# A decoder layer on Trainium2: conditioning with column tiles that hands its tiles to the delta stage

### Which function is being tuned?

```python
def reference(x, c, ada_w, ada_b, ...):
    cond = jax.nn.silu(c)
    mod = (cond @ ada_w[0] + ada_b[0])[:, None, :]           # 1024 -> 6 * 1024
    sh1, sc1, gt1, sh2, sc2, gt2 = jnp.split(mod, 6, axis=-1)
    hm = x * (1.0 + sc1) + sh1
    y = gdn_mixer(hm, ...)                                   # w_in, conv, gated delta rule, w_out
    x = layer_norm(alpha * x + (1.0 + gt1) * y, ln1_g[0], ln1_b[0])
    hf = x * (1.0 + sc2) + sh2
    y = hier_moe(hf, ...)                                    # 32 experts, top 2 in one of 4 groups
    return layer_norm(alpha * x + (1.0 + gt2) * y, ln2_g[0], ln2_b[0])

def gdn_mixer(h, w_in, conv_w, a_log, dt_bias, norm_g, w_out):
    qkv, z, a, b = jnp.split(h @ w_in, ...)                  # 4 * 1024 columns and 16 for a, b
    qkv = jax.nn.silu(causal_dwconv(qkv, conv_w))            # 8 heads of 128 each for q, k, v
    beta = sigmoid(b)
    g = -exp(a_log) * softplus(a + dt_bias)
    o = chunk_gated_delta_rule(l2norm(q), l2norm(k), v, g, beta)
    o = rms_norm(o) * norm_g * silu(z)
    return o @ w_out
```

### What does the change do?

Conditioning takes parts 0 and 1 only. Each is now made in four column tiles of 256 columns, written to partitions 0, 32, 64 and 96 (`tile_position`), from `ada_w` loaded in halves. The product for `a` and `b` uses plain float32 operands in four column tiles, whose sums are gathered with `pick`. The quarters go in the order 3, 2, 1, 0; quarters 3 to 1 go to HBM, quarter 0 stays in SBUF and is split there. The weights of heads 0 and 1 are loaded and split in conditioning, and the K and Q projections of item 0 are made there. Gate scalars, convolution taps, quarter 0, the split weights and two PSUM banks are handed over in SBUF and PSUM. Parts 2 to 5 are loaded near the end of the delta stage and made in column tiles in and behind its last item. In the expert stage the down remainders no longer wait for the last up remainder.

```diff
-def conditioning_phase(nc, c, x, ada_w, ada_b, w_in, a_log, dt_bias, mod_rows, hm_rows, gate_scalars, cum_rows):
+STRIPS = 4
+CW = D // STRIPS
+HALF = KT // 2
+ADA = 4
+ORDER = (3, 2, 1, 0)
+PRIME = 2
+SPLIT_PIECES = 4
+PK = KT // SPLIT_PIECES
+K_SLOT, Q_SLOT, V_SLOT, Z_SLOT = range(4)
+W_IN_PART = (1, 0, 2, 3)
...
+class Handed:
...
+        self.conv_all = sb("conv_all", [P, H, 3, TAPS])
+        self.scal_all = sb("scal_all", [P, ITEMS, NSC, QT])
+        self.cond = sb("cond", [P, KT])
+        self.w_raw = [sb(f"w_raw{i}", [P, PK, 4, P]) for i in range(2)]
+        with ExitStack() as first:
+            early = lambda name, shape: first.enter_context(nc.sbuf_tensor(f"first_{name}", shape, F32))
+            self.raw_hm = [early(f"raw_hm{i}", [P, KT, QW]) for i in range(2)]
+            self.ada = [early(f"ada{i}", [P, HALF, D]) for i in range(2)]
+            self.x_tok = [early(f"x_tok{i}", [P, QT, D]) for i in range(NQ)]
+        self.hm = sb("hm", [P, 2, 2, KT, QW], F32R)
+        self.w_hi, self.w_lo = [], []
+        for i in range(2):
+            self.w_hi.append(sb(f"w_hi{i}", [P, KT, 4, P], F32R))
+            self.w_lo.append(sb(f"w_lo{i}", [P, KT, 4, P], F32R))
+        self.pa = [ctx.enter_context(nc.psum_tensor(f"handed_pa{i}", [P, QW], F32)) for i in range(2)]
...
+def conditioning_phase(nc, handed, c, x, ada_w, ada_b, w_in, conv_w, a_log, dt_bias, hm_rows, cum_rows):
...
+            def load_ada(n):
+                j, b = divmod(n, 2)
+                sp.dma_start(ada[n][:], ada_v[:, b * HALF:(b + 1) * HALF, j * D:(j + 1) * D]).then_inc(ada_loaded[n], 16)
+
+            def load_w(n):
+                i, j = divmod(n, SPLIT_PIECES)
+                if n >= 2:
+                    sp.wait_ge(w_hi_made[n % 2], n // 2)
+                    sp.wait_ge(w_lo_made[n % 2], n // 2)
+                for s in range(4):
+                    sp.dma_start(w_raw[n % 2][:, :, s, :],
+                                 w_cols[:, j * PK:(j + 1) * PK, i * P + W_IN_PART[s] * D:(i + 1) * P + W_IN_PART[s] * D]).then_inc(w_loaded[n % 2], 16)
+
+            for n in range(ADA):
+                load_ada(n)
+            sp.wait_ge(cleared, 1)
+            for t in range(STRIPS):
+                sp.dma_start(mod[32 * t:32 * t + 1], ada_b.rearrange("a (j t n) -> a j t n", j=6, t=STRIPS)[:, 0:2, t]).then_inc(bias_loaded, 16)
+            for r in range(NQ):
+                if r == NQ - 1:
+                    load_w(0)
+                    load_w(1)
+                sp.dma_start(x_tok[r][:], x_v[ORDER[r]]).then_inc(x_loaded[r], 16)
+            for n in range(2, 2 * SPLIT_PIECES):
+                load_w(n)
...
+            def split_low(n):
+                i, j = divmod(n, SPLIT_PIECES)
+                part = slice(j * PK, (j + 1) * PK)
+                if j == 0:
+
+                    pool.wait_ge(x_transposed, KT * (2 * i + 2))
+                pool.wait_ge(w_hi_made[n % 2], n // 2 + 1)
+                nc.gpsimd.tensor_tensor(w_lo[i][:, part].rearrange("p k c n -> p (k c n)"),
+                                        w_raw[n % 2][:].rearrange("p k c n -> p (k c n)"),
+                                        w_hi[i][:, part].bitcast(F32).rearrange("p k c n -> p (k c n)"),
+                                        ALU.subtract).then_inc(w_lo_made[n % 2], 1)
+
...
+            for n in range(SPLIT_PIECES):
+                split_low(n)
+            pool.wait_ge(ab_t_done, NQ)
+            for k in range(KT):
+                pool.wait_ge(hm_hi, k + 1)
+                nc.gpsimd.tensor_tensor(hm[:, 0, 1, k, :], raw_hm[1][:, k, :], hm[:, 0, 0, k, :].bitcast(F32),
+                                        ALU.subtract).then_inc(hm_lo, 1)
+            for n in range(SPLIT_PIECES, 2 * SPLIT_PIECES):
+                split_low(n)
...
+            with nc.allow_non_contiguous_dma(reason="one value on each partition"):
+                for s in range(3):
+                    for j in range(TAPS):
+                        act.dma_start(conv_all[:, :, s, j],
+                                      conv_w[j, W_IN_PART[s] * D:(W_IN_PART[s] + 1) * D].rearrange("(h p) -> p h", p=P)).then_inc(conv_loaded, 16)
...
+            def split_high(n):
+                i, j = divmod(n, SPLIT_PIECES)
+                if j == 0:
+
+                    act.wait_ge(x_transposed, KT * (2 * i + 1))
+                act.wait_ge(w_loaded[n % 2], 64 * (n // 2 + 1))
+                nc.scalar.activation(w_hi[i][:, j * PK:(j + 1) * PK].rearrange("p k c n -> p (k c n)"),
+                                     w_raw[n % 2][:].rearrange("p k c n -> p (k c n)"), ACT.Copy).then_inc(w_hi_made[n % 2], 1)
...
+            def modulate(r):
+                for k in range(KT):
+                    n = KT * r + k
+                    act.wait_ge(x_transposed, n + 1)
+                    if r >= 2 and k == 0:
+
+                        act.wait_ge(ab_t_done, r - 1)
+                    if r >= 2 and k % QT == 0:
+                        act.wait_ge(hm_stored[r - 2][k // QT], 16)
+                    nc.scalar.activation(raw_hm[r % 2][:, k, :], pa[n % 2][:], ACT.Identity,
+                                         bias=shift_col[:, k:k + 1], scale=scale_col[:, k:k + 1]).then_inc(x_mod, 1)
+                    if r < NQ - 1 and k % QT == QT - 1:
+                        b = k // QT
+                        act.wait_ge(x_mod, n + 1)
+                        act.dma_start(hm_rows[ORDER[r], :, b * QT:(b + 1) * QT], raw_hm[r % 2][:, b * QT:(b + 1) * QT]).then_inc(hm_stored[r][b], 16)
+
             act.wait_ge(cols_saved, 2)
-            for q in range(NQ):
-                for k in range(KT):
-                    n = KT * q + k
-                    act.wait_ge(x_transposed, n + 1)
-                    if q >= 1:
-
-                        act.wait_ge(hm_lo, n - KT + 1)
-                        if k % QT == 0:
-                            act.wait_ge(hm_stored[k // QT], 16 * q)
-                    nc.scalar.activation(hm_f[:, k, :], p_x[:, n % 2, :], ACT.Identity,
-                                         bias=shift_col[:, k:k + 1], scale=scale_col[:, k:k + 1]).then_inc(x_mod, 1)
+            for r in range(NQ - 1):
+                modulate(r)
+            split_high(0)
+            split_high(1)
+            modulate(NQ - 1)
+            split_high(2)
...
-SPLIT_PIECES = 4
-PK = KT // SPLIT_PIECES
+        @block.tensor
+        def _(pe):
+            def part(j):
+                for b in range(2):
+                    n = 2 * j + b
+                    pe.wait_ge(ada_loaded[n], 16)
+                    for i in range(HALF):
+                        k = b * HALF + i
+                        for t in range(STRIPS):
+                            last = nc.tensor.matmul(p_mod[j][32 * t:32 * t + 1, 0:CW], cond[:, k:k + 1],
+                                                    ada[n][:, i, t * CW:(t + 1) * CW],
+                                                    start=(k == 0), stop=(k == KT - 1), tile_position=(0, 32 * t))
+                    last.then_inc(half_done, 1)
...
+
+            def alpha_beta(r):
+
+                pe.wait_ge(x_mod, KT * (r + 1))
+                if r == 0:
+                    pe.wait_ge(cleared, 4)
+                    pe.wait_ge(wab_loaded, 16)
+                else:
+                    pe.wait_ge(ab_t_saved, r)
+                for b in range(2):
+                    for t in range(STRIPS):
+                        k = 2 * t + b
+                        last = nc.tensor.matmul(p_ab_t[32 * t:32 * t + 2 * H, :], wab[:, k, :], raw_hm[r % 2][:, k, :],
+                                                start=(b == 0), stop=(b == 1), tile_position=(0, 32 * t))
+                last.then_inc(ab_t_done, 1)
...
+            def project(s, first, end):
+
+                for k in range(first, end):
+                    for part, (w, a) in enumerate(((w_hi, 0), (w_hi, 1), (w_lo, 0))):
+                        if k == 0 and part == 0:
+                            pe.wait_ge(x_mod, KT * NQ)
+                            for b in range(2):
+                                pe.wait_ge(w_hi_made[b], SPLIT_PIECES // 2)
+                                pe.wait_ge(w_lo_made[b], SPLIT_PIECES // 2)
+                        if part == 0:
+                            pe.wait_ge(hm_hi, k + 1)
+                        if part == 1:
+                            pe.wait_ge(hm_lo, k + 1)
+                        last = nc.tensor.matmul(pa[s][:], w[0][:, k, s, :], hm[:, 0, a, k, :],
+                                                start=(k == 0 and part == 0), stop=(k == KT - 1 and part == 2))
...
+            for r in range(1, NQ):
+                turn(r)
+                alpha_beta(r - 1)
+                gather_strips(r - 1)
+            alpha_beta(NQ - 1)
+            gather_strips(NQ - 1)
+            project(K_SLOT, 0, 6)
...
+            project(K_SLOT, 6, KT)
+            project(Q_SLOT, 0, 3)
+            pe.wait_ge(cum_lined, NQ)
```

(129 more changed lines are left out.)

313 lines of the change are left out of this document (133 added, 180 removed).

### What did one profiled run look like?

The page is one execution under the profiler, slowest core; times in us unless marked ns, Lnnn a source line. Parts: engine busy times, 40 slices in busy tenths (PEclk is TensorE's granted clock), DMA queues, the critical chain, the costliest instruction groups (busy, mean ns, idle before and its releaser), DMA issues. The chain is left out here.

```text
span 3145.5 us, 49904 instructions
## 1 busy us (share of the span) xinstructions
PE 2718.0 (86%) x15325; PEld 2271.7 (72%) x15326; DVE 1950.3 (62%) x3438; ACT 1136.8 (36%) x2072; POOL 914.4 (29%) x866
## 2 busy tenths in 40 slices
PE   7937999999999999999999699819999999999900
PEld 2326888888888888888888588618888888888700
DVE  1426777666666666766766587765447664555447
ACT  0223343333332332333332211116447664556312
POOL 0024333111110110111111155515235544444357
PEclk9978999999999999999999799859999999999955
DMA  8544434431332322313321344339568887887766
GB/s 331 205 98 177 158 110 152 171 141 71 119 121 92 119 99 87 118 65 121 118 75 57 109 141 154 123 120 366 193 246 320 334 331 283 291 309 273 274 234 213
DMA packets 223336, 559.96 MB, mean 178 GB/s; under 512 B 32038, under 2 KB 81318, under 8 KB 213414
## 3 DMA queue, kind: packets, MB, share of 16 engines
q1 hardware_dynamic: 201832, 479.98, 42.0%
q0 software_dynamic: 11808, 43.00, 4.1%
q10 hardware_dynamic: 9504, 34.61, 2.7%
HBM read 446.65 MB, written 110.88 MB: 177 GB/s over the span
## 5 line engine op out<-in xcount | busy, mean ns | idle before, releaser
L1115 PE MATMUL delta_pa<-delta_hm,delta_w_hi 128*128 (+1 forms) x2048 | 771.1, 421 | 64.7 <-POOL delta_w_lo L660 34.4
L1115 PEld LDWEIGHTS delta_pa<-delta_hm,delta_w_hi 128*128 128x128 f32 x2048 | 377.8, 191 | 116.6 <-issue 65.7
L1115 PE MATMUL delta_pa<-delta_hm,delta_w_lo 128*128 (+1 forms) x1024 | 411.7, 402 | 0.0
L1941 POOL TENSOR_TENSOR expert_down_lo<-expert_raw,expert_down_hi 128x1024 fp32r<-128x1024 f32 x128 | 303.1, 2403 | 242.6 <-DVE expert_up_lo L2034 233.7
L2034 DVE TENSOR_TENSOR expert_up_lo<-expert_raw,expert_up_hi 128x1024 fp32r<-128x1024 f32 x256 | 315.8, 1303 | 13.8 <-ACT expert_up_hi L1977 12.9
L795 ACT ACTIVATE delta_inv_t<-delta_b 128x256 f32<-128x256 f32 x384 | 147.7, 385 | 487.0 <-PE delta_b L1183 429.9
L1977 ACT CAST expert_up_hi<-expert_raw 128x1024 fp32r<-128x1024 f32 x256 | 246.8, 1063 | 52.7 <-DMA expert_raw<-in_w_up 52.7
L1140 PE MATMUL delta_b<-delta_inv,delta_lower 128*128 128x128 f32 x1536 | 238.9, 278 | 16.9 <-DVE delta_v_beta L961 15.6
L1140 PEld LDWEIGHTS delta_b<-delta_inv,delta_lower 128*128 128x128 f32 x1536 | 214.7, 192 | 42.9 <-DVE delta_inv L926 27.6
L889 DVE SCALAR_TENSOR_TENSOR delta_conv_acc<-delta_conv_in,delta_conv_w_item,delta_conv_acc 128x512 f32<-128x512 f32 x288 | 225.5, 783 | 2.5
L699 POOL TENSOR_TENSOR delta_o_s<-delta_o_s,delta_o_sum 128x4 f32<-128x4 f32 x32 | 16.0, 501 | 707.9 <-DVE delta_o_sum L1069 707.9
(11 more groups left out here) (328 smaller groups left out, 5830.3 us busy)
## 6 DMA issues: line engine op xcount, KB each, us to landing
expert_raw<-in_w_gate SPq DMA_DIRECT2D x128, 512.0 KB, 6.9
expert_raw<-in_w_up SPq DMA_DIRECT2D x128, 512.0 KB, 8.3
expert_raw<-in_w_down SPq DMA_DIRECT2D x64, 1024.0 KB, 7.6
delta_w_hi<-w_split SPq DMA_DIRECT2D x24, 2048.0 KB, 8.7
delta_w_lo<-w_split SPq DMA_DIRECT2D x24, 2048.0 KB, 14.0
y_rows<-expert_y_out ACTq DMA_DIRECT2D x50, 512.0 KB, 6.9
cond_ada<-in_ada_w SPq DMA_DIRECT2D x6, 4096.0 KB, 13.9
delta_w_raw<-in_w_in SPq DMA_DIRECT2D x128, 128.0 KB, 2.9
```

Of the source, the lines that this page charges most:

```text
L1115: last = nc.tensor.matmul(pa[c % 2][:], w[par][:, k, c, :], x, start=(k == 0 and part == 0), stop=(k == KT - 1 and part == 2))
L1941: nc.gpsimd.tensor_tensor(lo, raw[i][:, j, :], hi.bitcast(F32), ALU.subtract).then_inc(lo_made[i], 1)
```

### What were the times without the change?

| | us |
|---|---|
| measured time, median of 3 | 3147.69 (3146.43 to 3149.13) |
| the profiled execution, its own time | 3147.16 |
| its span in the profile | 3145.5 |
| first matmul of conditioning | 14.71 |
| last instruction of conditioning on VectorE | 172.89 |
| first operation of the delta stage (GpSimd) | 176.46 |
| first projection in the delta stage | 206.19 |
| last output tile of the delta stage on VectorE | 1777.99 |
| first matmul of mixer output | 1791.80 |

### What happened to the run time?

The kernel now needs 2.7% less time.

The changed kernel takes 3060.51 us (3058.72 to 3061.64, 4 runs) against 3147.06 us (3143.25 to 3149.13) for the kernel before: a ratio of 0.9726, 95% interval 0.9709 to 0.9743. That is faster by 86.6 us. The forecast was 3030 us, and its range of 3012 to 3056 misses the measured time by 4.5 us.

A forecast was written before the change was run, and what follows sets the result against it. The prediction took the kernel as bound first by transfers and TensorE's modulation parts, then by a serial handover. From 3148 us it took 71 for conditioning and 50 for the delta stage, added 3 at its end: 3030 us, range 3012 to 3056.

The forecast's parts named there:

- The delta stage's start: Delta stage ahead of item 0: only memsets, masks and projections V and Z left, some 20 us instead of 70, gain 50.
- The end of conditioning: Conditioning: ends at 102 us instead of 173, a gain of 71 us.
- 73 us of transfers: Conditioning: about 8 MB of ada_w, 8 of x, 4 of w_in and 6 of stores at 354 GB/s.
- some more for the tiny packets: Conditioning: the taps' tiny packets add some transfer time beyond 73 us; no size given.
- What the four parts cost before: Conditioning before the change: each part holds TensorE for 13.89 us, and four of the six leave.
- Column tiles: Modulation parts: if four column tiles run side by side, a part costs TensorE 3.5 us instead of 13.89.
- The rival, in which they run one after another: Column tiles run serially: four parts at the end, two ahead cost 10.4 us more each; slower kernel 0.02.
- The end of the delta stage: Behind the last item: the last part and its store add about 3 us.
- The expert stage: Expert stage: TensorE waited 6.2 us in 800 for up remainders; the freed order is worth nothing within 5 us.
- The rival, in which GpSimd's earlier work slows VectorE's up remainders: Expert stage: up remainders slow by 2 us in each of 32 experts, 64 us; slower kernel 0.02.

### Why was the prediction wrong?

**The main cause of the gain.** The kernel became faster by 86.6 us, ratio 0.9726 (0.9709 to 0.9743), because item 0 of the delta stage (the first of its 32 pieces of work, counted from the VectorE operation that waits for the masks) starts at 155.25 us instead of 246.31. The larger share is the hand-over, the tiles that conditioning leaves in SBUF and PSUM for the delta stage. From the first operation of the delta stage to item 0 it took 69.9 us before and takes 20.2 after, since quarter 0, the split weights of two heads, taps, gate scalars and the K and Q projections are there when the stage starts. That these 49.7 us come from the hand-over is read from the two traces; no run undid it by itself. The share of the four modulation parts that left conditioning was measured: with parts 2 to 5 left out of the kernel before, item 0 started 28.3 us sooner. The remaining 13 us of the 91.1 are what is left when both are subtracted, and no run splits them. At the end of the delta stage 6.4 us are given back.

**The delta stage's start: right.** Forecast were some 20 us from the stage's first operation to item 0, bounded by the masks on GpSimd. Measured are 20.2 us, and the VectorE operation that marks item 0 waits for the masks (16.68 us).

**The end of conditioning: wrong, and with it the sum.** The prediction gave this stage a gain of 71 us, with item 0 at 125 us; measured are 41.4 and 155.25. It took 73 us of transfers for the bound, with the modulation of the last quarter, GpSimd's weight pieces and the remainders of quarter 0 one after another behind them. The modulation of the last quarter starts at 84.5 us, 11.5 late, and from there to the delta stage's first operation it takes 50.6 us instead of some 33 (102 less 73, and an estimate of 3.6 for the passage between the stages, from the 172.89 to 176.46 us of the kernel before). Three things were missing:

1. ScalarE's program issues twelve transfers of the convolution taps ahead of its first modulation. They occupy it from 4.79 to 56.74 us, while shift and scale lie ready from 34.8 us and TensorE idles 21.34 us. The prediction counted the small packets as a load on the transfers ("some more for the tiny packets") and not as time of the engine that issues them. With the taps issued by SyncE behind the last load of x, the kernel took 3041.5 us, 19.0 less, and item 0 started 16.6 us sooner. This is the largest part of the miss. The modulation of the last quarter then started at 66.2 us, so the transfers did not have to hold it until 73.
2. Quarter 0's roundings were given to VectorE ahead of its last alpha-beta copy and the gate chain (the row of small operations that makes the gate scalars), and they run beside GpSimd's remainders. The same cast of 128x512 takes 0.42 us alone and 1.43 here, 11.47 us for eight. With them on ScalarE the kernel took 3053.8 us, 6.7 less, and item 0 started 7.1 us sooner. The prediction followed GpSimd's pieces (2.36 us each) through the end of conditioning and left VectorE's queue out.
3. The gate chain itself has no term in the sum, though it ended conditioning in the kernel before, where it took 11.1 us (15.3 now). ScalarE rounds the last four weight pieces in it and behind it, and GpSimd idles 4.92 and 7.12 us waiting for them. The first of the two waits went away with the roundings on ScalarE; the second stood at 7.12 and 7.13 us with either edit alone and at 5.88 with both. No run took the weight pieces out from behind the chain, so its price is read from the traces.

With the taps and the roundings both moved, item 0 started at 134.24 us, 9 us from the forecast, and the kernel took 3039.3 us. So the two edits together bring back 21.0 of the 30.3 us. They do not add up as separate delays: beside the first edit the second is worth some 2 us (2.2 us of time, within the intervals, and 1.8 us of the trace). The remaining 9 us lie in the end of conditioning too: the modulation of the last quarter started at 63.6 us there, and the delta stage's first operation still came 50.5 us later. In that trace the weight loads stand behind the taps on SyncE until 71.80 us, and ScalarE waits 6.50 us for the third piece; and the gate chain takes 25.0 us, with seven of its 128x128 operations at 1.2 to 2.5 us where they take 0.2 to 0.3 otherwise. What each of these costs was not tried.

**What the four parts cost before: less than their time on TensorE.** The prediction names 13.89 us of TensorE for each of the four parts that leave, 55.6 in all, but its sum does not use that price. Leaving them out freed 28.3 us at item 0. TensorE then waited 16.5 us for VectorE's splits, which it did not before; the rest of the difference is not accounted for.

**Column tiles: right.** Forecast were 3.5 us for a part if the four tiles run side by side; measured are 3.63 instead of 13.89, 3.8 times as fast. The rival, in which they run one after another and cost 10.4 us more each, did not come true. The Trainium skill, page "TensorE: Matmul & The Clock Gate", section "Packing small matmuls — row/col tiling", says that matmuls in different 32-wide tiles of the array run concurrently and gives 2.38 times for three column tiles; the trace agrees with the first and shows a larger factor for four. They matter at one place: with all tiles on one output row, mixer output started 40.3 us later, and item 0 at the same time.

**The end of the delta stage: the right mechanism, too small.** Forecast were 3 us behind the last item. From the last output tile on VectorE to the first operation of mixer output it took 4.5 us before and takes 9.8 after, 5.3 more: the last part ends at 1691.6 us, and four stores of modulation rows follow that the next stage waits for. From item 0 to the first operation of mixer output it is 6.4 us more (1542.6 against 1536.2). Another 3.2 us are longer in mixer output, for which no cause was found; the same stretch took 263.3 to 265.1 us in the runs with the changed delta stage and 262.0 before.

**The expert stage: 0.8 us beyond its bound.** The prediction let the freed down remainders be worth nothing within 5 us. Experts to combine took 5.8 us less (902.2 against 908.0); with the wait put back TensorE waited 6.2 us for up remainders instead of 1.0, and the kernel took 3065.6 us against 3060.5, with overlapping intervals. The rival, in which GpSimd's earlier work slows VectorE's up remainders by 2 us in each expert, did not come true: eight pieces of 1367 ns in an expert against 1303 before make 0.5 us, and with only the taps or only the roundings moved it was 1306 and 1308 ns. These 5.8 us, which the forecast did not count on, hide a part of its miss.

The range was too narrow as well: 26 us above the forecast, for a sum in which one term of 71 us had been put together without the program order of ScalarE and VectorE.

### What carries over to other kernels?

When work is moved ahead of a stage, follow the program of every engine that takes part, issues included: an issue counts in no busy time, and twelve small ones at the head of ScalarE's program held its first modulation back for 22 us and the delta stage's item 0 for 16.6. An engine that is needed early should not issue transfers that can be issued later or by an idle queue; and on the other queue the place matters too, since there they stood ahead of the weight loads. Two delays that are each real alone need not add up: try the edits together and read where the second one ends. And to price work that leaves a stage, ask what stands behind it: 55.6 us of TensorE were worth 28.3. A kernel whose routing depends on data cannot be priced by its total when a run changes the data; the landmarks up to the point where the data act can.

### What did the runs show of the hardware?

- The same issues take very different times. The twelve tap issues took 10.21 us on SyncE's queue in the kernel before (from 196.4 us, while 86 GB/s were moved), 51.95 on ScalarE's queue in the first 57 us, where the DMA engines were busy throughout (272 to 387 GB/s), and 22.88 and 27.10 on SyncE's behind the loads of x. On SyncE's queue eight weight issues took 3.98 and 4.97 us in the kernel before (from 183.4 and 190.8 us) and 20.03 in the changed kernel (from 23.2 us). The slow ones stand behind several loads of 2048 KB that had not landed. A busy set of DMA engines alone does not make them slow: during the 4.97 us 326 GB/s were moved. No run isolated the cause.

- VectorE slows beside GpSimd by whole factors in conditioning: casts 0.42 to 1.43 us, a 128x128 operation of the gate chain 0.22 to 2.36. In the expert stage, where the freed down remainders run beside VectorE's up remainders more of the time, GpSimd went from 2402 to 2610 ns a piece and VectorE from 1302 to at most 1367. The Trainium skill, page "SBUF — State Buffer", section "SBUF: two separate sides", says that the two share a pair of ports by an exclusive lock, held for an instruction, against VectorE's operations with two SBUF inputs or in a two-port mode. The trace agrees: beside GpSimd's remainders the copy from PSUM at 105.01 us takes 0.68 us, as it does at 72.35 us (0.69), where GpSimd is idle, while the casts and the chain, SBUF to SBUF, are slowed.
- Four column tiles of a float32 matmul with one output row run 3.8 times as fast as the plain form (3.63 against 13.89 us for 8 x 1024 columns), and four tiles of 256 columns on one output row, one after another, take 1.89 us a row block against 0.61 side by side.
